# Turning x by VectorE's 32x32 block transpose in a four-layer encoder trunk

### What is the reference?

```python
def reference(x, ...):
    for layer in range(4):
        if layer % 2 == 0:      # x @ w_in (1024 x 6144); pooling branch and short gated convolution; @ w_out (2048 x 1024)
            y = pool_conv_layer(x, ...)
        else:                   # x @ w_in (1024 x 6144); spatial gating over blocks of 128 and a 31-tap convolution; @ w_out
            y = sgu_conformer_layer(x, ...)
        x = layer_norm(ALPHA * x + y, ln_g[layer], ln_b[layer])
    return x
```

### What does the change do?

The `T` event leaves TensorE and ScalarE; VectorE does it for all layers, with one instruction that transposes every 32x32 block of a tile. For that, a tile is loaded as four column groups of 256 channels, each into 32 partitions, four rows (at distances given by `t`) beside one another. A partition of `xT` then holds other channels than before, so the rows of the weight units are reordered on the host to match. VectorE waits for the end of the last unit of the stage before, since `xT` is read until then. GpSimd's load of a tile waits for VectorE's transpose of the tile four before it.

```diff
 def in_subs(l, s):
-        return [(-144, 16), (-128, 128)] + subtiles(a, b, 0)
+        return [(-144, 32), (-128, 128)] + subtiles(a, b, 0)
...
 def tile_rows(k, idx):
-        return a.rearrange("(b f) d -> f b d", f=4) if l % 2 else a
+        return a.rearrange("(i t) d -> i t d", i=32) if l % 2 else a.rearrange("(t i) d -> i t d", i=32)
...
 def tensor(e):
-            if what == "T":
...
-                b = take(ac if l % 2 else dv, "T", k, idx)
-                pe.wait_ge(x_in[sl], x_in[sl].at("x", k, idx))
-                pT = bank(b).bitcast(BF16)
-                for j in range(8):
-                    i = e.transpose(out=pT[:, j * n:(j + 1) * n], in_=xb16[0:n, sl, j * 128:(j + 1) * 128], identity=ident[0:n, 0:n])
...
 def scalar(e):
-                e.activation(out=xT[:, :, c0:c0 + n], in_=i, func=AF.Copy).then_inc(ac.sem, ac.up("T", k, idx))
...
 def vector(e):
-            elif what == "T" and SEQ[ev[1]][0] % 2 == 0:
+            elif what == "T":
...
-                dve.wait_ge(mm, mm.at("T", k, idx))
-                e.tensor_copy(out=xT[:, :, c0:c0 + n], in_=i).then_inc(dv.sem, dv.up("T", k, idx))
+                dve.wait_ge(x_in[sl], x_in[sl].at("x", k, idx))
+                if idx == 0 and k > 0:
+                    dve.wait_ge(mm, mm.at("unit", unit_end[k - 1]))
+                e.transpose(out=xT[:, :, c0:c0 + n].rearrange("p k (t i) -> p t k i", i=32),
+                            in_=xb16[:, sl, 0:8 * n].rearrange("p (t k j) -> p t k j", k=8, j=32)).then_inc(dv.sem, dv.up("T", k, idx))
...
 def gpsimd(e):
-                    pool.wait_ge(mm, mm.at("T", *tile_of[g - 4]))
+                    pool.wait_ge(dv, dv.at("T", *tile_of[g - 4]))
...
-                e.dma_start(out=xb16[0:n, g % 4, :], in_=tile_rows(k, idx)).then_inc(x_in[g % 4].sem, x_in[g % 4].up("x", k, idx))
+                for q in range(4):
...
+                        e.dma_start(out=xb16[q * 32:(q + 1) * 32, g % 4, 0:8 * n].rearrange("p (t c) -> p t c", c=256),
+                                    in_=tile_rows(k, idx)[:, :, q * 256:(q + 1) * 256]).then_inc(x_in[g % 4].sem, x_in[g % 4].up("x", k, idx))
...
 def _unit(w, cols):
-    return np.ascontiguousarray(sub.reshape(8, 128, n).transpose(1, 0, 2)).reshape(128, 8 * n)
+    return np.ascontiguousarray(sub.reshape(4, 8, 32, n).transpose(0, 2, 1, 3)).reshape(128, 8 * n)
```

More of the change, by code:

```diff
@@ L556, in emit_in @@
     cid = sb("cid_s", [128, 160], BF16)
-    ident = cid[:, 0:128]
     rep32 = cid[:, 128:160]
@@ L687, in tile_rows, with phase_rows @@
         a = t[t0 + off:t0 + off + n, :]
-        return a.rearrange("(b f) d -> f b d", f=4) if l % 2 else a
+        return a.rearrange("(i t) d -> i t d", i=32) if l % 2 else a.rearrange("(t i) d -> i t d", i=32)
+    def phase_rows(k, idx, f):
+        l, s = SEQ[k]
+        t0, n = in_subs(l, s)[idx]
+        t, off = x_of[l]
+        return t[t0 + off:t0 + off + n, :].rearrange("(b f) d -> f b d", f=4)[f, :, :]
     def seg_rows(t, off, seg):
@@ L744, in unit_ready @@
                 pe.wait_ge(w_in[j % 3], w_in[j % 3].at("w", j))
-            x = ac if l % 2 else dv
-            pe.wait_ge(x, x.at("T", k, len(in_subs(*SEQ[k])) - 1))
+            pe.wait_ge(dv, dv.at("T", k, len(in_subs(*SEQ[k])) - 1))
         def out_products(kp, idx, ks, first, last):
@@ L767, in tensor @@
             what = ev[0]
-            if what == "T":
[L769 to L772, removed]
-                b = take(ac if l % 2 else dv, "T", k, idx)
-                pe.wait_ge(c_cid, c_cid.at("cid"))
-                pe.wait_ge(x_in[sl], x_in[sl].at("x", k, idx))
-                pT = bank(b).bitcast(BF16)
-                for j in range(8):
-                    i = e.transpose(out=pT[:, j * n:(j + 1) * n], in_=xb16[0:n, sl, j * 128:(j + 1) * 128], identity=ident[0:n, 0:n])
-                i.then_inc(mm.sem, mm.up("T", k, idx))
-            elif what == "v":
+            if what == "v":
                 _, k, idx, j0, j1 = ev
@@ L786, in tensor @@
                     pe.wait_ge(w_in[j % 3], w_in[j % 3].at("w", j))
-                    pe.wait_ge(ac, ac.at("T", k, idx))
+                    pe.wait_ge(dv, dv.at("T", k, idx))
                     for kc in range(8):
@@ L1162, in vector @@
                 c0 = t0 - STS[s][0] + hc(l, s)
-                dve.wait_ge(mm, mm.at("T", k, idx))
-                i = bank(banks["T", k, idx]).bitcast(BF16)[:, 0:8 * n].rearrange("p (j t) -> p j t", j=8)
-                e.tensor_copy(out=xT[:, :, c0:c0 + n], in_=i).then_inc(dv.sem, dv.up("T", k, idx))
+                sl = plan.tile_no[k, idx] % 4
+                dve.wait_ge(x_in[sl], x_in[sl].at("x", k, idx))
+                if idx == 0 and k > 0:
+                    dve.wait_ge(mm, mm.at("unit", unit_end[k - 1]))
+                if k == 0 and idx == 1:
+                    dve.wait_ge(dv, dv.n)
+                e.transpose(out=xT[:, :, c0:c0 + n].rearrange("p k (t i) -> p t k i", i=32),
+                            in_=xb16[:, sl, 0:8 * n].rearrange("p (t k j) -> p t k j", k=8, j=32)).then_inc(dv.sem, dv.up("T", k, idx))
             elif what == "v":
@@ L1366, in vector @@
                     dv.mark("blockend", k)
+    unit_end = {UNITS[j][0]: j for j in range(len(UNITS))}
     th_slot = {}
@@ L1391, in gpsimd @@
                         pool.wait_ge(y, y.at(*key))
-                e.dma_start(out=xb16[0:n, g % 4, :], in_=tile_rows(k, idx)).then_inc(x_in[g % 4].sem, x_in[g % 4].up("x", k, idx))
+                for q in range(4):
+                    if l % 2 and n == 32:
+                        for f in range(4):
+                            e.dma_start(out=xb16[q * 32 + f * 8:q * 32 + f * 8 + 8, g % 4, 0:256],
+                                        in_=phase_rows(k, idx, f)[:, q * 256:(q + 1) * 256]).then_inc(x_in[g % 4].sem, x_in[g % 4].up("x", k, idx))
+                    else:
+                        e.dma_start(out=xb16[q * 32:(q + 1) * 32, g % 4, 0:8 * n].rearrange("p (t c) -> p t c", c=256),
+                                    in_=tile_rows(k, idx)[:, :, q * 256:(q + 1) * 256]).then_inc(x_in[g % 4].sem, x_in[g % 4].up("x", k, idx))
             elif what == "mark":
@@ L1671, in prepare_inputs @@
     w_ga = np.stack([np.stack([_unit(wie[i], np.concatenate([blk(1024, 2 * j), blk(1024, 2 * j + 1)])) for j in range(4)]) for i in range(2)])
-    w_at = np.stack([np.ascontiguousarray(wie[i][:, 0:1024].T.reshape(4, 2, 128, 1024).transpose(2, 0, 1, 3)).reshape(128, 8192) for i in range(2)])
+    w_at = np.stack([np.ascontiguousarray(wie[i][:, 0:1024].T.reshape(4, 2, 128, 4, 8, 32).transpose(2, 0, 1, 4, 3, 5)).reshape(128, 8192) for i in range(2)])
     w_o = []
```

### What did one profiled run look like?

How to read it: one execution, slowest core, us unless ns; L and a number is a source line. 1 busy time by engine, 2 the same in 40 slices (tenths; PEclk the granted TensorE clock), 3 DMA queues, 4 the chain that set the end, 5 groups by cost and what they waited for, 6 DMA issues and landing times.

```text
span 4392.2 us, 70932 instructions; the slowest of 8 cores (4370.4 to 4392.2 us)
## 1 busy us (share of the span) xinstructions
PE 4133.7 (94%) x24416; PEld 2314.0 (53%) x24416; DVE 2256.0 (51%) x3618; ACT 1331.9 (30%) x2430; POOL 789.3 (18%) x939
## 2 busy tenths in 40 slices
PE   6799999998989998999999999999998999999998
PEld 3445455554544545465645455455555464656564
DVE  2466564875252442626266564767743526262625
ACT  1223232233242332323323222222322323242423
POOL 3131202112013040302021212202020302011112
PEclk9899999999999999999999999999999999999999
DMA  9757674545859577474649446343458564737472
GB/s 240 192 156 141 152 154 131 163 159 127 225 128 196 164 152 200 139 205 136 204 129 186 120 134 141 122 147 132 153 153 195 155 190 119 199 118 208 128 208 87
DMA packets 388112, 701.56 MB, mean 160 GB/s; under 512 B 203138, under 2 KB 225026, under 8 KB 357044
## 3 DMA queue, kind: packets, MB, share of 16 engines
q1 hardware_dynamic: 288276, 538.73, 40.1%
q0 software_dynamic: 99488, 158.30, 19.1%
HBM read 652.78 MB, written 171.64 MB: 188 GB/s over the span
## 4 chain that ended last, share of the span: by engine, by line
PE 75%; DMA 13%; SPq 3%; DVE 3%; issue 3%; POOL 2%; ACT 1%; DVEq 0%; POOLq 0%; ACTq 0%
PE ps L728 47%; PE ps L762 16%; PE ps L912 5%; PE ps L789 3%; DMA xb<-xs_a 3%; DMA U<-wc_s 3%; SPq L1609 1%; DMA xb<-xin 1%; DMA wout_bf<-w_b 1%; SPq L1618 1%; DMA zd<-concat 1%; DMA xb<-xs_b 1%; PE ps L778 1%; POOL rbuf L1455 1%; PE ps L928 1%
## 5 line engine op out<-in xcount | busy, mean ns | idle before, releaser
L728 PE MATMUL ps<-xT,wbuf 128*128 128x384 bf16 (+5 forms) x14208 | 2529.8, 340 | 36.0 <-ACT U L1041 17.4
L728 PEld LDWEIGHTS ps<-xT,wbuf 128*128 128x128 bf16 x14208 | 1378.2, 98 | 1139.4 <-issue 56.9
L762 PE MATMUL ps<-wout_bf,concat 128*128 128x512 bf16 (+1 forms) x4192 | 925.2, 382 | 17.9 <-DVE concat L1364 12.4
L762 PEld LDWEIGHTS ps<-wout_bf,concat 128*128 128x128 bf16 (+1 forms) x4192 | 409.6, 98 | 513.8 <-issue 35.0
L969 ACT ACTIVATE rbuf<-rbuf,mvt 128x1024 f32<-128x1024 f32 (+1 forms) x131 | 150.4, 1148 | 841.4 <-DVE rbuf L1184 727.4
L912 PE MATMUL ps<-U 128*128 128x224 bf16 (+1 forms) x2880 | 285.0, 262 | 76.4 <-DMA U<-wc_s 63.9
L1455 POOL TENSOR_TENSOR rbuf<-rbuf,lnb 128x1024 f32<-128x1024 f32 (+1 forms) x131 | 307.9, 2350 | 266.0 <-ACT rbuf L969 246.8
L1303 DVE SCALAR_TENSOR_TENSOR concat<-U,ps 128x384 bf16<-128x384 bf16 (+1 forms) x168 | 94.6, 568 | 501.5 <-PE ps L728 466.8
L1322 DVE SCALAR_TENSOR_TENSOR U<-ps,colp,Bias 128x224 f32<-128x224 f32 (+1 forms) x320 | 116.8, 428 | 431.4 <-PE ps L892 431.4
L1179 DVE SCALAR_TENSOR_TENSOR rbuf<-rbuf,ps 128x512 f32<-128x512 f32 x262 | 176.9, 683 | 302.6 <-PE ps L762 226.9
L912 PEld LDWEIGHTS ps<-U 128*128 128x128 bf16 x2880 | 266.7, 101 | 98.0 <-issue 89.5
(11 more groups left out here) (86 smaller groups left out, 2879.6 us busy)
## 6 DMA issues: line engine op xcount, KB each, us to landing
wbuf<-wu_s SPq DMA_DIRECT2D x232, 1024.0 KB, 6.4
U<-wc_s SPq DMA_DIRECT2D x320, 288.0 KB, 6.0
xs_a<-rbuf POOLq DMA_DIRECT2D x65, 512.0 KB, 3.0
wu_s<-w_o POOLq DMA_DIRECT2D x96, 256.0 KB, 10.5
rbuf<-xs_a SPq DMA_DIRECT2D x40, 512.0 KB, 7.3
wc_s<-U SPq DMA_DIRECT2D x64, 288.0 KB, 4.0
rbuf<-xin SPq DMA_DIRECT2D x33, 512.0 KB, 4.0
xb<-xs_a POOLq DMA_DIRECT2D x65, 256.0 KB, 14.4
```

Source lines behind the costliest of these rows:

```text
L728: i = e.matmul(bank(b)[:, 0:n], lhsT=wbuf[:, slot, kc, c0:c0 + 128], rhs=a, start=kc == 0, stop=kc == 7)
L762: i = e.matmul(bank(b)[0:n, 0:512], lhsT=concat[:, kq, c0:c0 + n], rhs=wout[:, kq, h * 512:(h + 1) * 512], start=kq == first, stop=kq == last)
```

### How long did it take before?

| what | before |
|---|---|
| time, median of 3 runs | 4400.02 us |
| profiled execution: its own time, its span | 4393.87 us, 4392.2 us |
| TensorE products, busy | 4133.7 us (94%) |
| VectorE, busy | 2256.0 us (51%) |
| ScalarE, busy | 1331.9 us (30%) |
| GpSimd, busy | 789.3 us (18%) |
| DMA queues, share of 16 engines: hardware, software | 40.1%, 19.1% |
| DMA packets | 388112 |
| chain that ended last: TensorE, DMA | 75%, 13% |

### What was expected?

The prediction took TensorE, busy 94% of the span, to bound the kernel. Terms of -25, +32, -10, +7 and +15 us summed to +19, giving 4420 us, range 4335 to 4530.

### What happened to the run time?

Faster: a run takes 0.67% less time than it did.

| what | before | after |
|---|---|---|
| time, median of 20 runs | 4696.34 us | 4388.93 us |
| lowest of 20 runs | 4388.25 us | 4355.36 us |
| ratio after to before | | 0.9933, 95% interval 0.9905 to 0.9961 |
| profiled execution: its own time, its span | 4393.87 us, 4392.2 us | 4358.72 us, 4357.1 us |

The kernel became 0.67% faster, about 29 us of 4390. The two medians hold disturbed runs as well, in which one die ran at a lower clock, and are no measure of the change; the ratio leaves those runs out.

The account below looks back on a forecast made before the run.

Parts of the forecast that it names:

- even layers: turns beside out products: Ten even stages: transposes run on VectorE beside out products, about 39 us leave TensorE, a late fifth tile costs some; net -25 us.
- odd boundaries without steps: The two odd stages without pending normalisation steps gain 5 us each, -10 us.
- odd boundaries with steps: Eight odd stages with normalisation steps pending: turns, statistics and steps share VectorE's queue; +4 us a stage, +32.
- later start: At the kernel's start, 16 load issues instead of 4 cost +7 us.
- smaller pieces on busy DMA engines: Loads of x move four times as many pieces of a quarter of the size, costing +15 us.
- VectorE's price: VectorE's block transpose of 128x1024 takes 1.25 us, scaled from its 1.08 us pass over 896 elements.
- the first wait of the odd layers: Odd stages with steps pending: first four turns stand behind them; TensorE idles about 4 us where transposes took 1.95.
- loads that land later, so that TensorE waits for the fifth tile again: Odd stages with steps: loads start about 6 us later, landing takes 15 to 20 us, not 13.4; TensorE waits again.

### Why was the prediction wrong?

The time was forecast as 4420 us, a rise of 20, and fell by about 0.67%. The main cause of what was measured: the turns of x (its transposes, 128 rows at a time), 77.1 us of TensorE's own time in the kernel before, and with them its waits for late tiles, left the queue of the engine that bounds the kernel. By the traces, with the time of each boundary between two stages (turns, out products and, in odd layers, `v` products) taken as the median over the cores, the eight boundaries into even layers and the two into odd layers without pending normalisation steps gave 48.8 us (26.9 and 21.9). In the eight odd boundaries with steps pending (pieces of the second normalisation of the stage before) 17.7 us were given back, because TensorE waits there for VectorE, which has turns, statistics and normalisation steps in one queue. With each turn done twice these eight grew by another 66 us, and the even ones not at all; with the odd layers put back alone the eight fell to 617.3 us from 632.7. This is shown. A part of the gain in the odd layers is the loads' own: with the loads cut into four and the turns left on TensorE, the two odd boundaries without steps gave 7.2 us, the eight with steps fell by 12.3, and the even ones rose by 24.1.

The forecast's sum, term by term:

| term | forecast us | measured us |
|---|---|---|
| even layers: turns beside out products | -25 | -26.9 in eight of the ten stages |
| odd boundaries without steps | -10 | -21.9 |
| odd boundaries with steps | +32 | +17.7 |
| later start | +7 | +8.6, of which 7.8 come back in stage 0 |
| smaller pieces on busy DMA engines | +15 | none seen; other bodies -7.2 |
| sum | +19 | -35.5 with all parts (the last even boundary and the end: +2.0) |

**Right: VectorE's price.** One turn was put at 1.25 us and took 1.24 us alone, and 1.155 us in a row of four (4.62 us). The Trainium skill, "Vector Engine (DVE) Microarchitecture Reference", section 3.8, says that the transpose is pipelined to one element per cycle per lane. With the clock of 0.96 GHz that the Trainium skill, "VectorE: DVE Perf Modes", section Specifications, gives for VectorE, an estimate for 1024 elements is 1.07 us. The trace agrees: 1.155 us in a row, under 0.1 us more.

**Right in size, in part by luck: the even layers.** The forecast took 39 us for the turns of all ten even stages off TensorE and gave some back because a late fifth tile would block VectorE. Neither is in the traces: in the eight boundaries that gained, TensorE's turns took about 28 us (medians over the cores), close to the 26.9 gained, and in the later even layer VectorE waited 0.8 us in all for loads (`xs_b`).

**Right: the first wait of the odd layers.** TensorE was forecast to idle about 4 us behind the pending steps and idled 3.52. But that position is not a cost of its own: with the first four turns moved ahead of two steps the wait came back three tiles later as 5.05 us for a PSUM bank that comes free only behind VectorE's statistics, and the eight boundaries took 631.7 us instead of 632.7.

**Wrong: loads that land later, so that TensorE waits for the fifth tile again.** This is the step that failed. I scaled the landing of a whole tile, 13.4 us in the median, up to 15 to 20 us for the quarters; over the span a quarter landed in 5.9 us. In the odd stage that the forecast rested on, a tile's transfer landed in 18.3 us (median of three) before, and a quarter in 3.9 us (median of twelve) after; with the loads alone cut into four it was 9.9 us:

```profile
xb<-xs_a POOLq DMA_DIRECT2D x3, 256.0 KB, 18.3
```

```profile
xb<-xs_a POOLq DMA_DIRECT2D x12, 64.0 KB, 3.9
```

```profile
xb<-xs_a POOLq DMA_DIRECT2D x12, 64.0 KB, 9.9
```

So the cut alone shortened it there, and the rest came with the later issue or the other placement, which no run separates. The first tile's four issues took 4 x 0.54 us, so that tile lands some 6 us after the first issue (an estimate from these two). VectorE came to it 15 us after the first issue, held up by its own queue, and found it there. Over the span VectorE waited 4.6 us for loads from `xs_a` and `xs_b` (3.8 and 0.8), where TensorE had waited 50.6 (46.4 and 4.2).

The timelines show the second half of this error. In the kernel before, the turn of the fifth tile stood in TensorE's queue ahead of the `v` products (those with x's tile as the stationary operand) of the third and fourth tile, which had long been turned. In the first odd stage without pending steps TensorE waited 11.33 us there, with these products ready behind it. In the changed kernel the stage's `v` products (the trace holds 109 of 112) run in one row, and TensorE waits 3.47 us ahead of them only:

```profile
1013.23 7.07 PE L789 MATMUL ps<-wbuf,xT 128*128 128x512 bf16 x32
1031.63 1.01 PE L778 MATMUL ps<-cid_s,xb 128*128 128x128 bf16 x8 [11.33 <-DMA xb<-xs_a]
1032.44 4.66 PE L789 MATMUL ps<-wbuf,xT 128*128 128x512 bf16 x16
```

```profile
992.56 25.54 PE L781 MATMUL ps<-wbuf,xT 128*128 128x512 bf16 x109 [3.47 <-DVE xT L1153]
```

(The first of the two is the kernel before, the second the one after; start us, us, what, idle before.) I had counted for such a stage only the turns and a little, -5 us; it gave -9 to -13.

**Mis-sized: the odd boundaries with steps.** The mechanism was right, +32 was nearly twice too much. I had read one stage with seven tiles, in which the kernel before lost 7.66 us to a load, and supposed that the wait would stay. It went, and paid for VectorE's queue: the four boundaries with seven tiles changed by -2.7 us together. The four with six tiles had no such wait to lose (0.4 us in one that I read afterwards) and rose by 20.4, about 5 each. In that one TensorE's idle time grew by about 5 us and the turns took 3.2 us off, but the `v` products behind the waits also ran slower: the granted clock over the boundary was 1.00 before and 0.96 after, and behind a wait of 2.17 us 15 products took 5.30 us, where 16 take 3.61 at full clock. The forecast had no term for that. (The boundary before, then after: window, length and TensorE busy, clock, DMA share, GB/s; then the slow products.)

```profile
3892.23:3967.99 75.76, 72.74 (x370) 1.00 0.46 142
```

```profile
3821.18:3902.31 81.13, 72.88 (x315) 0.96 0.44 132
```

```profile
3851.17 5.30 PE L781 MATMUL ps<-wbuf,xT 128*128 128x512 bf16 x15 [2.17 <-DVE xT L1153]
```

**Not seen: contention.** The 15 us for smaller pieces rested on the packet count alone. The packets rose from 388112 to 420074, and TensorE's waits for the convolution weights, its largest waits for a DMA, did not grow (63.9 us before, 63.2 after, each on its slowest core). With the loads quartered and nothing else changed, the kernel took 1.0031 of before (0.9978 to 1.0083): what the quarters cost in the even boundaries they gave back in the odd ones.

Open: the 7.2 us that the other stage bodies lost lie within what differs between cores, and were not traced to anything. Why a quarter lands so much sooner in the odd layers is open as well.

### What carries over to other kernels?

An operation that waits for data costs the engine that holds it in its queue more than its own time: everything ready behind it waits too. So moving it to an engine with slack can be worth more than its busy time (21.9 us in the two odd boundaries without steps, where the turns took about 8). In the queue of an engine that is already the limit in that stage it costs its full time (66.0 us for 65 when each turn was done twice). Price such a move stage by stage, with the waits of each kind of stage read separately; a stage that has a wait to lose and one that has none will move in opposite directions. When reordering inside the receiving queue only moves the wait, the amount of work is the limit. Where the slowest of several cores sets the time, look at the median core too before a ratio is explained.

### What did the runs show of the hardware?

In these traces TensorE's granted clock fell with waits of some us, so that a wait cost more than its length. In the kernel before, around its 7.66 us wait (window, TensorE busy, granted clock, DMA share, GB/s):

```profile
1265.00:1277.60 12.60, 12.60 (x83) 1.00 1.05 243
1277.60:1285.30 7.70, 0.07 (x1) 0.68 0.79 101
1285.30:1292.00 6.70, 6.68 (x29) 0.61 0.01 2
1292.00:1352.00 60.00, 58.91 (x285) 1.00 0.63 132
```

The 6.7 us behind the wait ran at a mean of 0.61 of full speed, between the two levels of 1.2 and 2.4 GHz, and eight turns took 1.01 us there instead of 0.61. With the loads alone quartered, a stretch of 7.6 us in an even boundary that held a wait of 3.0 us had 0.78; in the kernel before, with a wait of 0.9 us in that place, it had 1.00.

In three of the profiled executions two neighbouring cores had a lower clock than the others over one boundary and the stage behind it: 0.84 and 0.84 (cores 0 and 1), 0.80 and 0.93 (2 and 3), 0.80 and 0.85 (6 and 7). They lost 21 to 28 us each, about 0.5 to 0.6% of the time.

Cutting a transfer into four did not slow it in all places: with the loads alone quartered, TensorE waited 1.83 us for the fifth tile of that odd stage instead of 7.66, but in an even stage 3.0 us instead of 0.9. GpSimd needed 6.38 us there to issue twelve transfers.
